# A two-layer encoder step: the opening woven from two tiles, gate row steps on later tiles

## The chip, the cores and the metric

The kernel runs on one core of one Trainium2 chip. Its engines work in parallel, each through its own list of instructions in order, and wait for each other by semaphores: TensorE (PE) multiplies matrices, VectorE (DVE) and ScalarE (ACT) work on elements, GpSimd (POOL) does some slow element work, and SyncE (SP) issues the DMA transfers. The metric is the device time of one execution in microseconds, as the median of several runs. Before the change it is 1831.57 us (1830.93 to 1833.03 in 3 runs).

## What is computed

One inference step of a two-layer streaming encoder for two request groups, a prompt of 512 positions and a sample of 32. The kernel treats them as 544 columns. Per layer, cut to what matters here:

```
xn = rmsnorm(x, g_mix)
(q_a, k_a, v_a, q_m, k_m, v_m, o_m, i_m, f_m, b_c, c_c, h_c) = jnp.split(xn @ w_in, offs, axis=-1)
o_a = diff_attn(q_a, k_a, v_a, lam, rel_bias)            # 4 heads
ig = i_m + gb[0]; lf = log_sigmoid(f_m + gb[1])          # the gates of the mLSTM
F = cumsum(lf); D = where(causal, F[t] - F[j] + ig[j], -inf)
mt = maximum(F + m, max(D)); s = (q_m k_m) * exp(D - mt)  # chunks of 64 frames
h_m = mlstm(...) ; o_c = short_conv(b_c, c_c, h_c)
x = x + concat(o_a, h_m, o_c) @ w_out
x = x + cross_attention(rmsnorm(x, g_cross), memory)
x = x + (silu(xn @ w_gate) * (xn @ w_up)) @ w_down       # xn = rmsnorm(x, g_ffn)
```

At the end stands one more RMSNorm. Outputs are both groups' results, the new keys and values, and the mLSTM and convolution states.

## The kernel before

**Units, tiles and steps.** x lies in on-chip memory as xT, features on 128 partitions, eight blocks (k = 0 to 7) of 544 columns. A projection is cut in *tiles* of 128 output features, a tile in *units* of one weight load (128 by 1024). A unit has eight *k steps*. Weights and activations are split in a high and a low part (w_hi, w_lo, xn_hi, xn_lo), and a k step does w_lo*xn_hi, w_hi*xn_lo and w_hi*xn_hi for two halves of 272 columns: six matmuls (lines 766, 768, 769), into one of two PSUM slots, proj0 and proj1, used in turn. A slot is written again only when its tile was read out ("evac").

**What sets the order.** `build_layer` writes one list of steps for a layer, and every engine walks through the same list and does its own part of each step. A step `unit` (n, a, b) does k steps a to b of unit n. At a == 0 ScalarE and VectorE also split the weights of unit n + 1 (w_hi by a copy at line 1013, w_lo by a subtraction at line 1213), unless n is in the set `early`; at the unit's end the tile is read out, on VectorE mostly. SP issues the weight loads in three buffers (`raw`), each when the split of three units earlier is done. SP too walks through the list, so a step that waits on SP holds back the weights behind it.

**The opening.** SP issues x in four transfers of two blocks, weight 0 behind the first, then constants, parameters, weights 1 and 2, the memory input (`m_in`, 1 MB) and the bias table (1 MB). ScalarE makes xn_hi (line 991) and squares (line 992) for each k, and behind k = 1 the first w_hi. VectorE makes xn_lo (line 1191), adds the squares into ssum (line 1197), and makes the first w_lo (line 1189) ahead of k = 2. The layer's first tile is `gates` (unit 0), in three pieces of 3, 3 and 2 k steps. Between them stand `norm_sum` (PE sums ssum over the partitions, line 546, and VectorE takes the inverse root) and `norm` (PE spreads the root to all partitions, lines 804 and 811, ScalarE copies it to rstd at lines 1062 and 1064).

**The row steps.** The evac of gates scales the gate values by rstd and adds biases (lines 1237 to 1243). SP then spreads them by eight small DMAs into `rows`, one row a head and chunk. From here a chain leads to the mLSTM, one piece behind each of the tiles ml 0 to 5, o 0 and o 1: `params`, `rows_scan` 0 (log-sigmoid, with ScalarE's Exp and Ln, and a running sum in six doubling steps), `rows_scan` 1 (a running maximum), `rows_last`, `rows_carry` (behind it GpSimd makes six diag products, line 1592), `rows_turn`, and `lam` (the lambda of the attention: VectorE multiplies and sums, ScalarE's Exp, three more VectorE operations). The four `mem_split` steps, which split the memory input, stand one each behind the tiles ml 2 to ml 5. Behind o 1 ScalarE takes the sigmoid of `mo`, and the mLSTM begins: `ml_score`, half of tile c, `ml_turn` (transposes, line 864), and so on. `ml_turn` writes the PSUM banks from which VectorE made w_ml (line 1446) and, after ScalarE's Exp of w_ml (line 1098), s_ml (line 1453).

Of the kernel before, what the change touches and what calls it, by code (L numbers as in the profile page):

```python
# [7 lines left out]
F32 = mybir.dt.float32  # L8
# [50 lines left out]
GATE_ROWS = (11, 9, 10)  # L59
N_IN, U_ST, LAM_C, GB, M_IN, N_PAR = 36, 38, 42, 44, 46, 50  # L60
# [37 lines left out]
def build_layer(l, units, tiles, early):  # L98
# [53 lines left out]
    steps.extend([gates[0], ("norm_sum", 0), gates[1], ("norm", 0), gates[2]])  # L152

    rows = [("params", 0), ("rows_scan", 0), ("rows_scan", 1), ("rows_last", 0), ("rows_carry", 0), ("rows_turn", 0), ("lam", 0), None]
    for n, ((kind, j), step) in enumerate(zip([("ml", n) for n in range(6)] + [("o", 0), ("o", 1)], rows)):
        steps.extend(tile(kind, j))
# [4 lines left out]
        if step:  # L161
            steps.append(step)
# [115 lines left out]
class Plan:  # L278


    def __init__(self):
        self.units, self.tiles, self.early = [], [], set()
        self.steps = [build_layer(l, self.units, self.tiles, self.early) for l in range(DEPTH)]
# [43 lines left out]
def hybrid_streaming_encoder_step(nc, dram, out):  # L327
    ctx = ExitStack()
    with ctx:
# [47 lines left out]
        one_t = sb("one_t", [P, 1])  # L377
        u_out = sb("u_out", [P, 2, 2, 2])
# [103 lines left out]
        y_done, e_out, sel_set = sem("y_done"), sem("e_out"), sem("sel_set")  # L482
# [97 lines left out]
        with nc.Block() as block:  # L580
            @block.sync
            def _(sp):
# [4 lines left out]
                load(xT[:, 0:2, :], dram["x"][:, 0:2, :], p_x[0])  # L587
                load(raw[:, 0], dram["weights"][0].rearrange("p (k c) -> p k c", c=P), raw_in[0])
                for c in range(1, KT // 2):
                    load(xT[:, 2 * c:2 * c + 2, :], dram["x"][:, 2 * c:2 * c + 2, :], p_x[c])  # L590
                load(const[:], dram["consts"], p_c)
                load(par[:], dram["params"], p_par)
                for n in range(1, RAW):
                    load(raw[:, n], dram["weights"][n].rearrange("p (k c) -> p k c", c=P), raw_in[n])
                load(m_in[:], dram["mem"], p_m)
                load(bias[:], dram["bias"], p_bias)

                for l in range(DEPTH):
# [11 lines left out]

                    def load_past(h):
# [9 lines left out]
                    for kind, j in PLAN.steps[l]:  # L621
                        if kind == "loads":
                            if l:
# [5 lines left out]
                        elif kind == "unit":  # L629
# [15 lines left out]
                            if u["kind"] == "gates":  # L645

                                sp.wait_ge(S.biased, 1)
                                for q in range(2):
                                    for h in range(H_M):
                                        load(rows[h:HC:H_M, q, :],  # L650
                                             gst[h:h + 1, q, :].rearrange("o (c t) -> o c t", c=NC_M), S.rows_spread)
# [10 lines left out]
                            if u["kind"] == "cv" and u["j"] == H_X - 1:  # L662
                                tile_read(sp, l, "cv", H_X - 1)
                                tile_read(sp, l, "cv", H_X - 2)
                                load(to("p_mem_v").rearrange("l b (t p) h d -> p (l b t) (h d)", p=P), mv[:], S.mv_stored)
                        elif kind == "rows_turn":
# [314 lines left out]
            def _(act):  # L981
                af = nc.scalar.activation
                own = [0]

                act.wait_ge(p_g, 16)
                for k in range(KT):
                    if k % 2 == 0:
                        act.wait_ge(p_x[k // 2], 16)
                    if k >= 3:
                        act.wait_ge(p_add, k - 2)  # L990
                    af(xn_hi[:, k, :], xT[:, k, :], ACT.Copy, scale=g_first[:, k:k + 1]).then_inc(p_xh, 1)
                    af(sq[:, k % 2, :] if k else ssum[:], xT[:, k, :], ACT.Square).then_inc(p_sq, 1)
                    if k == 1:
# [673 lines left out]
```

## Time and profile before

| | |
|---|---|
| median of 3 runs | 1831.57 us |
| the profiled execution | 1837.14 us |
| its span | 1835.2 us |
| PE busy | 1774.2 us, 97% |
| VectorE busy | 941.0 us, 51% |
| ScalarE busy | 592.9 us, 32% |
| chain that ended last | PE 89%, DVE 6%, ACT 2%, issue 2% |
| granted TensorE clock, mean | 0.990 |

The page of the profile gives busy times and the chain of work that ended last. The times of its views are microseconds from the span's start; outside the span lie 1.94 us of the execution. The page's slices show PE busy at 6 tenths in the first slice of 46 us and at 8 to 9 tenths or more in the others but the last. Matmuls overlap, so a row's duration is longer than the distance to the next.

### The profile page before, as it was taken

The page shows a single profiled execution, that of the slowest core. Times are in us where ns is not written, and L with a number is a line of the kernel's source. Part 1 is how long each engine was busy: PE and PEld are TensorE (multiplying, and loading weights), DVE is VectorE, ACT ScalarE, POOL GpSimd, SP SyncE. Part 2 cuts the span into 40 slices and gives each one's busy share as a digit, 9 for nine tenths or more (in the row PEclk, how much of TensorE's full clock was granted, in tenths as well). Part 3 has the DMA queues.
Part 4 walks back from the last instruction along what each step waited for, and adds up shares of the span by engine and source line. Part 5 has one row for each costly group of instructions (what it writes and reads, how often), then busy time and mean ns, then how long its engine had stood idle before and what let it go on. Part 6 is the DMA issues. An engine that isn't in the chain of part 4 may idle for free.

```text
span 1835.2 us, 33632 instructions
## 1 busy us (share of the span) xinstructions
PE 1774.2 (97%) x14360; PEld 1701.7 (93%) x14360; DVE 941.0 (51%) x2074; ACT 592.9 (32%) x1037; POOL 21.0 (1%) x22
## 2 busy tenths in 40 slices
PE   6999999999999999999999889999999999999996
PEld 6999889998899999999999888899889999999996
DVE  5674776544454434434566557755445443443444
ACT  4311344523332212212432124543333322222222
POOL 0100000000000000000010000000000000000000
PEclk9998999999999999999999999999999999999998
DMA  5222424224122222222332342242332232222232
GB/s 199 81 59 65 84 84 149 82 80 128 60 75 90 93 90 83 93 84 90 116 97 68 50 73 77 94 138 81 98 104 69 81 93 93 81 93 93 81 93 82
DMA packets 55690, 166.27 MB, mean 91 GB/s; under 512 B 10616, under 2 KB 13432, under 8 KB 55288
## 3 DMA queue, kind: packets, MB, share of 16 engines
q1 hardware_dynamic: 55544, 164.14, 29.7%
q8 instruction: 114, 1.87, 0.4%
q14 instruction: 32, 0.26, 0.0%
HBM read 152.92 MB, written 11.15 MB: 89 GB/s over the span
## 4 chain that ended last, share of the span: by engine, by line
PE 89%; DVE 6%; ACT 2%; issue 2%; another core or an unknown queue 0%; DMA 0%; DVEq 0%; SPq 0%; ACTq 0%
PE proj L766 25%; PE proj L768 24%; PE proj L769 24%; PE work L957 2%; PE work L944 2%; PE work L973 2%; DVE w_lo L1213 1%; PE proj L756 1%; PE proj L757 1%; PE proj L758 1%; PE work L921 1%; PE work L811 1%; PE work L546 1%; PE work L932 1%; PE proj L761 1%
## 5 line engine op out<-in xcount | busy, mean ns | idle before, releaser
L769 PE MATMUL proj<-xg_hi,w_hi 128*128 128x272 f32 x1664 | 445.5, 286 | 0.0
L768 PE MATMUL proj<-xg_lo,w_hi 128*128 128x272 f32 x1664 | 445.1, 286 | 0.0
L1213 DVE TENSOR_TENSOR w_lo<-raw,w_hi 128x1024 fp32r<-128x1024 f32 (+1 forms) x269 | 324.6, 1207 | 125.3 <-ACT w_hi L1013 124.5
L768 PE MATMUL proj<-xn_lo,w_hi 128*128 128x272 f32 x1376 | 375.0, 291 | 0.0
L769 PE MATMUL proj<-xn_hi,w_hi 128*128 128x272 f32 x1376 | 374.3, 291 | 0.0
L766 PE MATMUL proj<-xg_hi,w_lo 128*128 128x272 f32 x1664 | 346.3, 289 | 2.3 <-DVE w_lo L1213 2.3
L1013 ACT ACTIVATE w_hi<-raw 128x1024 fp32r<-128x1024 f32 (+1 forms) x269 | 277.6, 1036 | 169.8 <-PE proj L769 169.6
L768 PEld LDWEIGHTS proj<-xg_lo,w_hi 128*128 128x128 f32 x1664 | 312.6, 188 | 0.0
L769 PEld LDWEIGHTS proj<-xg_hi,w_hi 128*128 128x128 f32 x1664 | 312.5, 188 | 0.0
L766 PE MATMUL proj<-xn_hi,w_lo 128*128 128x272 f32 x1376 | 297.4, 298 | 13.9 <-DVE w_lo L1189 11.2
L768 PEld LDWEIGHTS proj<-xn_lo,w_hi 128*128 128x128 f32 x1376 | 263.3, 191 | 0.0
L769 PEld LDWEIGHTS proj<-xn_hi,w_hi 128*128 128x128 f32 x1376 | 262.7, 191 | 0.0
L766 PEld LDWEIGHTS proj<-xg_hi,w_lo 128*128 128x128 f32 x1664 | 259.0, 188 | 3.2 <-DVE w_lo L1213 2.8
L766 PEld LDWEIGHTS proj<-xn_hi,w_lo 128*128 128x128 f32 x1376 | 218.6, 192 | 18.9 <-DVE w_lo L1189 11.2
L768 PE MATMUL proj<-hid_lo,w_hi 128*128 128x272 f32 x704 | 189.9, 289 | 0.0
L769 PE MATMUL proj<-hid_hi,w_hi 128*128 128x272 f32 x704 | 189.1, 286 | 0.0
L1295 DVE TENSOR_TENSOR xT<-xT,proj 128x272 f32<-128x272 f32 x160 | 62.7, 434 | 233.5 <-PE proj L769 233.5
L766 PE MATMUL proj<-hid_hi,w_lo 128*128 128x272 f32 x704 | 144.4, 286 | 0.0
L768 PEld LDWEIGHTS proj<-hid_lo,w_hi 128*128 128x128 f32 x704 | 132.3, 188 | 0.0
L769 PEld LDWEIGHTS proj<-hid_hi,w_hi 128*128 128x128 f32 x704 | 132.0, 187 | 0.0
L766 PEld LDWEIGHTS proj<-hid_hi,w_lo 128*128 128x128 f32 x704 | 109.7, 188 | 0.0
L1038 ACT ACTIVATE hid_hi<-hid 128x544 fp32r<-128x544 f32 x44 | 29.0, 659 | 221.1 <-DVE hid L1304 221.1
(281 smaller groups left out, 1864.1 us busy)
## 6 DMA issues: line engine op xcount, KB each, us to landing
raw<-in_weights SPq DMA_DIRECT2D x270, 512.0 KB, 3.5
xT<-in_x SPq DMA_DIRECT2D x4, 544.0 KB, 6.1
out_k_fm<-kh SPq DMA_DIRECT2D x8, 272.0 KB, 4.2
out_y_fm<-y SPq DMA_DIRECT2D x8, 272.0 KB, 2.4
out_p_att_v<-vtok_a SPq DMA_DIRECT2D x8, 256.0 KB, 3.5
out_mk_fm<-mkT SPq DMA_DIRECT2D x8, 256.0 KB, 4.2
xkT<-in_mem_kT SPq DMA_DIRECT2D x8, 256.0 KB, 3.3
xv<-in_mem_v SPq DMA_DIRECT2D x8, 256.0 KB, 3.8
```

Of the source, the lines that this page charges most:

```text
L546: nc.tensor.matmul(bank[:, n * t:n * t + n], x[:, P * t:P * t + P], columns, start=True, stop=True)
L756: mm(o, xl[:, c], wh, start=first, stop=False)
L766: mm(pb[h][:, 0:HALF], wl, xh[:, a:b], start=first, stop=False)
L768: mm(pb[h][:, 0:HALF], wh, xl[:, a:b], start=False, stop=False)
L769: last = mm(pb[h][:, 0:HALF], wh, xh[:, a:b], start=False, stop=final)
L944: last = mm(wk[3][:, 0:m], v, aT[0:kk, job(j) % 2, m * t:m * t + m], start=(t == 0), stop=(t == nt - 1))
L957: last = mm(wk[job(j) % 2][0:m, 0:N_MEM], qc[:, r, d, q0:q0 + m], mkT[:, 2 * h + d, :] if i < NQ else xkT[:, r, d, :], start=(d == 0), sto ...
L973: last = mm(wk[3][:, 0:SEQ], mv[:, t, c:c + P], pT[:, r, t, 0:SEQ], start=(t == 0), stop=(t == 1))
L1013: af(w_hi[:, n % NHL, 0:nt, :], raw[:, n % RAW, 0:nt, :], ACT.Copy).then_inc(split_hi, 1)
L1038: af(hid_hi[:, j % HID, :], hid[:, j % 2, :], ACT.Copy).then_inc(S.hid_hi_s, 1)
L1213: v.tensor_tensor(w_lo[:, s, 0:nt, :], raw[:, r, 0:nt, :], w_hi[:, s, 0:nt, :].bitcast(F32), ALU.subtract).then_inc(split_lo, 1)
L1295: v.tensor_tensor(xT[:, j, a:b], xT[:, j, a:b], proj[s][h][:, 0:HALF], ALU.add).then_inc(slot_free[s], 1)
```

## The change

All of it is in layer 0; layer 1 keeps its order.

1. A copy of one column on ScalarE (`warm`) stands ahead of the opening's work.
2. SP issues the first two x blocks as two transfers, weight 1 behind blocks 2 and 3, weight 2 ahead of the parameters, and the memory and bias loads only at step `loads`.
3. In the opening, weights 0, 1 and 2 are split behind k = 1, 4 and 7 (`SPLIT_AT`), the last two thus ahead of their usual place. ScalarE makes xn_hi ahead of its wait for the adds, not behind it.
4. The k steps 0 to 3 of tile ml 0 stand between those of gates, one and one. All eight of gates come ahead of `norm_sum`; the other four of ml 0 and the first half of ml 1 stand between `norm_sum` and `norm`.
5. gates is copied out of PSUM by ScalarE without scaling (`gates_out`), and scaled by rstd later, in on-chip memory. The evacs of gates and ml 0 stand behind `norm` (set `held`), and so does the spread of the rows on SP.
6. Both scans stand behind ml 2, `rows_last` behind ml 4, `rows_carry` behind ml 5, `rows_turn` behind o 0, `lam` behind o 1. The `mem_split` steps stand in two pairs, behind ml 3 and o 0.

```diff
+SPLIT_AT = (1, 4, 7)
...
+    if l == 0:
+        tile("ml", 0)
+        g, m = ([("unit", (n, k, k + 1)) for k in range(KT)] for n in range(2))
+        early.update((0, 1))
+        held.update((0, 1))
+        for k in range(KT):
+            steps.extend([g[k], m[k]] if k < KT // 2 else [g[k]])
+        third = tile("ml", 1)
+        steps.extend([("gates_out", 0), ("norm_sum", 0), *m[KT // 2:], third[0], ("norm", 0), ("evac", 0), ("evac", 1), third[1]])
...
-    rows = [("params", 0), ("rows_scan", 0), ("rows_scan", 1), ("rows_last", 0), ("rows_carry", 0), ("rows_turn", 0), ("lam", 0), None]
+    rows = [[], [("rows_scan", 0)], [("rows_scan", 1)], [("rows_last", 0)], [("rows_carry", 0)], [("rows_turn", 0)], [("lam", 0)], []]
+    if l == 0:
+        rows[1:] = [[], [("rows_scan", 0), ("rows_scan", 1)], [], [("rows_last", 0)], [("rows_carry", 0)], [("rows_turn", 0)], [("lam", 0)]]
...
-        if l == 0 and 2 <= n < 2 + KT // 2:
-            steps.append(("mem_split", n - 2))
+        if l == 0 and n in (3, 6):
+            steps.extend([("mem_split", n // 3 * 2 - 2), ("mem_split", n // 3 * 2 - 1)])
...
+                for c in range(KT // 2):
+                    if c == 0:
+                        load(xT[:, 0:1, :], dram["x"][:, 0:1, :], p_x[0])
+                        load(xT[:, 1:2, :], dram["x"][:, 1:2, :], p_xodd)
+                    else:
+                        load(xT[:, 2 * c:2 * c + 2, :], dram["x"][:, 2 * c:2 * c + 2, :], p_x[c])
+                    if c < 2:
+                        load(raw[:, c], dram["weights"][c].rearrange("p (k c) -> p k c", c=P), raw_in[c])
                 load(const[:], dram["consts"], p_c)
+                load(raw[:, 2], dram["weights"][2].rearrange("p (k c) -> p k c", c=P), raw_in[2])
...
                         if kind == "loads":
-                            if l:
+                            if l == 0:
+                                load(m_in[:], dram["mem"], p_m)
+                                load(bias[:], dram["bias"], p_bias)
+                            else:
...
+                act.wait_ge(p_set, 1)
+                af(warm[:], one_t[:], ACT.Copy)
...
+                    if k in SPLIT_AT:
+                        n = SPLIT_AT.index(k)
+                        act.wait_ge(raw_in[n], 16)
+                        af(w_hi[:, n], raw[:, n], ACT.Copy).then_inc(split_hi, 1)
...
+                        elif kind == "gates_out":
+                            act.wait_ge(unit_done, 1)
+                            for h, (a, b) in enumerate(HALVES):
+                                af(gst[:, 0, a:b], proj[0][h][0:H_M, 0:HALF], ACT.Copy)
+                                af(gst[:, 1, a:b], proj[0][h][32:32 + H_M, 0:HALF], ACT.Copy).then_inc(slot_free[0], 1)
...
+                            if l == 0:
+                                tile_read(dve, l, "gates", 0)
+                                v.tensor_tensor(gst[:, 0, 0:T], gst[:, 0, 0:T], rstd[0:H_M, :], ALU.mult)
+                                settle(v.tensor_tensor(gst[:, 1, 0:T], gst[:, 1, 0:T], rstd[0:H_M, :], ALU.mult))
```

**Place 1, PE's first matmuls.** proj00 and proj01 are the halves of slot 0 (tile gates), proj10 and proj11 those of slot 1 (tile ml 0). Before:

```order
L766 MATMUL proj00<-xn_hi,w_lo 128x272
L766 MATMUL proj01<-xn_hi,w_lo 128x272
L768 MATMUL proj00<-xn_lo,w_hi 128x272
L769 MATMUL proj00<-xn_hi,w_hi 128x272
L768 MATMUL proj01<-xn_lo,w_hi 128x272
L769 MATMUL proj01<-xn_hi,w_hi 128x272
L766 MATMUL proj00<-xn_hi,w_lo 128x272
```

After:

```order
L788 MATMUL proj00<-xn_hi,w_lo 128x272
L788 MATMUL proj01<-xn_hi,w_lo 128x272
L790 MATMUL proj00<-xn_lo,w_hi 128x272
L791 MATMUL proj00<-xn_hi,w_hi 128x272
L790 MATMUL proj01<-xn_lo,w_hi 128x272
L791 MATMUL proj01<-xn_hi,w_hi 128x272
L788 MATMUL proj10<-xn_hi,w_lo 128x272
```

The second k step in PE's order is now one of ml 0, which needs the weights of unit 1.

The same stretch on VectorE. Before:

```order
L1191 SCALAR_TENSOR_TENSOR xn_lo<-xT,g_first,xn_hi 128x544 x2
L1197 TENSOR_TENSOR ssum<-ssum,sq 128x544
L1189 TENSOR_TENSOR w_lo<-raw,w_hi 128x1024
L1191 SCALAR_TENSOR_TENSOR xn_lo<-xT,g_first,xn_hi 128x544
L1197 TENSOR_TENSOR ssum<-ssum,sq 128x544
L1191 SCALAR_TENSOR_TENSOR xn_lo<-xT,g_first,xn_hi 128x544
```

After:

```order
L1220 SCALAR_TENSOR_TENSOR xn_lo<-xT,g_first,xn_hi 128x544 x2
L1225 TENSOR_TENSOR w_lo<-raw,w_hi 128x1024
L1230 TENSOR_TENSOR ssum<-ssum,sq 128x544
L1220 SCALAR_TENSOR_TENSOR xn_lo<-xT,g_first,xn_hi 128x544
L1230 TENSOR_TENSOR ssum<-ssum,sq 128x544
L1220 SCALAR_TENSOR_TENSOR xn_lo<-xT,g_first,xn_hi 128x544
L1230 TENSOR_TENSOR ssum<-ssum,sq 128x544
L1220 SCALAR_TENSOR_TENSOR xn_lo<-xT,g_first,xn_hi 128x544
L1225 TENSOR_TENSOR w_lo<-raw,w_hi 128x1024
```

The first w_lo stands ahead of the first add, and a second w_lo, that of unit 1, stands behind the fifth xn_lo.

**Place 2, VectorE between the two scans** (mk is the evac of a tile ml 2 or ml 3, the 36x64 operations are those of the rows). Before, from scan 0's last operation to the first of scan 1:

```order
L1322 TENSOR_TENSOR rows<-rows 36x32
L1213 TENSOR_TENSOR w_lo<-raw,w_hi 128x1024
L1229 SCALAR_TENSOR_TENSOR mk<-proj,rstd 128x272 x2
L1342 TENSOR_TENSOR mem_lo<-m_in,mem_hi 128x512
L1389 TENSOR_TENSOR rows<-rows 36x64
```

After, from scan 0's last operations on, and the end of scan 1 with what follows it:

```order
L1359 COPY rows<-rows 36x32
L1360 TENSOR_TENSOR rows<-rows 36x32
L1429 TENSOR_TENSOR rows<-rows 36x64
L1359 COPY rows<-rows 36x1
L1360 TENSOR_TENSOR rows<-rows 36x63
```

```order
L1359 COPY rows<-rows 36x32
L1360 TENSOR_TENSOR rows<-rows 36x32
L1431 MEMSET rown 1x36
L1246 TENSOR_TENSOR w_lo<-raw,w_hi 128x1024
L1262 SCALAR_TENSOR_TENSOR mk<-proj,rstd 128x272 x2
```

No weight split stands between the scans any more; the next one comes behind both.

**Place 3, ScalarE ahead of the mLSTM** (lam_s is lambda's Exp, mo the sigmoid, w_ml the mLSTM's Exp). Before:

```order
L1094 ACTIVATE lam_s<-lam_s 128x2
L1013 ACTIVATE w_hi<-raw 128x1024
L1030 ACT_TABLE_LOAD
L1030 ACTIVATE mo<-mo 128x1088
L1098 ACT_TABLE_LOAD
L1098 ACTIVATE w_ml<-w_ml 128x512
```

After:

```order
L1040 ACTIVATE w_hi<-raw 128x1024
L1057 ACT_TABLE_LOAD
L1057 ACTIVATE mo<-mo 128x1088
L1126 ACT_TABLE_LOAD
L1126 ACTIVATE lam_s<-lam_s 128x2
L1130 ACTIVATE w_ml<-w_ml 128x512
```

Lambda's Exp has moved from ahead of the sigmoid to behind it, next to that of w_ml.

## Rows read from the trace of the kernel before

**Rows 1.** The page, busy time, share and instructions of each engine.

```profile
PE 1774.2 (97%) x14360; PEld 1701.7 (93%) x14360; DVE 941.0 (51%) x2074; ACT 592.9 (32%) x1037; POOL 21.0 (1%) x22
```

**Rows 2.** Waits of PE, 0 to 180 us: in total, times, longest.

```profile
PE proj L766 <- DVE w_lo L1189: 11.2, 1, 11.2
PE work L546 <- DVE ssum L1197: 3.8, 1, 3.8
```

**Rows 3.** Timeline of the opening: start, us, engine line op out<-in [idle before].

```profile
5.21 1.28 ACT L991 ACT_TABLE_LOAD   x1 [5.21 <-DMA xT<-in_x]
6.50 0.75 ACT L991 ACTIVATE xn_hi<-xT,g_first 128x544 fp32r<-128x544 f32 x1
...
9.96 1.23 DVE L1189 TENSOR_TENSOR w_lo<-raw,w_hi 128x1024 fp32r<-128x1024 f32 x1
...
13.34 0.72 DVE L1197 TENSOR_TENSOR ssum<-ssum,sq 128x544 f32<-128x544 f32 x1
...
14.67 0.72 DVE L1197 TENSOR_TENSOR ssum<-ssum,sq 128x544 f32<-128x544 f32 x1
...
19.53 1.84 PE L546 MATMUL work<-ones,ssum 128*128 128x1 f32 x8 [3.83 <-DVE ssum L1197]
...
23.02 0.65 PE L766 MATMUL proj<-xn_hi,w_lo 128*128 128x272 f32 x2
...
24.38 0.65 PE L766 MATMUL proj<-xn_hi,w_lo 128*128 128x272 f32 x2
...
27.52 0.50 PE L766 MATMUL proj<-xn_hi,w_lo 128*128 128x272 f32 x2
...
27.80 0.60 ACT L1064 ACTIVATE rstd<-work 128x512 f32<-128x512 f32 x1 [1.07 <-PE work L811]
...
31.22 0.49 DVE L1242 TENSOR_SCALAR gst<-gst,par 4x544 f32<-4x544 f32 x1
```

**Rows 4.** Windows, 4 to 5 us: busy of engines, granted clock, DMA share, GB/s.

```profile
4.00:5.00 1.00, 0.00 (x0) 0.00 (x0) 0.00 (x0) 0.00 (x0) 0.00 (x0) 1.00 1.02 383
```

**Rows 5.** Timelines of SP, PE and VectorE around the row scans.

```profile
32.15 6.04 SPq L584 DMA_DIRECT2D rows<-gst  x8
...
41.16 0.42 PE L766 MATMUL proj<-xn_hi,w_lo 128*128 128x272 f32 x2
...
46.39 1.23 DVE L1213 TENSOR_TENSOR w_lo<-raw,w_hi 128x1024 fp32r<-128x1024 f32 x1
...
47.67 0.51 PE L766 MATMUL proj<-xn_hi,w_lo 128*128 128x272 f32 x2 [0.32 <-DVE w_lo L1213]
...
48.83 0.21 DVE L1389 TENSOR_TENSOR rows<-rows 36x64 f32<-36x64 f32 x1
...
51.00 1.18 DVE L1213 TENSOR_TENSOR w_lo<-raw,w_hi 128x1024 fp32r<-128x1024 f32 x1
```

**Rows 6.** Timelines of VectorE and ScalarE, lambda and the first w_ml.

```profile
74.86 0.23 DVE L1436 TENSOR_SCALAR par<-par 128x4 f32<-128x4 f32 x1 [0.27 <-ACT lam_s L1094]
...
75.24 0.15 DVE L1439 TENSOR_SCALAR lam<-lam 128x1 f32<-128x1 f32 x1
...
79.94 0.68 DVE L1446 TENSOR_TENSOR w_ml<-work,gcol 128x512 f32<-128x512 f32 x1
...
83.82 0.63 ACT L1098 ACTIVATE w_ml<-w_ml 128x512 f32<-128x512 f32 x1
```

**Rows 7.** Timelines of GpSimd's last diag product and PE's ml_score.

```profile
72.26 1.04 POOL L1592 TENSOR_TENSOR diag<-gate_lo,const 32x512 fp32r<-32x512 f32 x1
...
79.03 0.82 PE L835 MATMUL work<-diag,sel 128*128 128x512 f32 x2
```

**Rows 8.** Timeline of PE behind long waits in layer 1.

```profile
1090.59 0.47 PE L932 MATMUL work<-const,s_a 128*128 128x128 f32 x1 [4.92 <-DVE ms L1313]
...
1095.29 0.28 PE L761 MATMUL proj<-mem_hi,w_lo 128*128 128x256 f32 x1
...
1819.89 1.02 PE L546 MATMUL work<-ones,ssum 128*128 128x1 f32 x8 [2.43 <-DVE ssum L1373]
```

More of the change, by code:

```diff
@@ L95, in lay_bias, with build_layer @@
     return out
-def build_layer(l, units, tiles, early):
+def build_layer(l, units, tiles, early, held):
     steps = []
@@ L151, in build_layer @@
     gates = tile("gates", 0)
[L152 to L156 removed]
+    if l == 0:
[8 more added lines that the diff above has]
+    else:
+        steps.extend([gates[0], ("norm_sum", 0), gates[1], ("norm", 0), gates[2]])
+    rows = [[], [("rows_scan", 0)], [("rows_scan", 1)], [("rows_last", 0)], [("rows_carry", 0)], [("rows_turn", 0)], [("lam", 0)], []]
+    if l == 0:
+        rows[1:] = [[], [("rows_scan", 0), ("rows_scan", 1)], [], [("rows_last", 0)], [("rows_carry", 0)], [("rows_turn", 0)], [("lam", 0)]]
+    for n, (kind, j) in enumerate([("ml", n) for n in range(6)] + [("o", 0), ("o", 1)]):
+        if l or n > 1:
+            steps.extend(tile(kind, j))
         if n == 1:
             steps.append(("loads", 0))
[L159 to L162 removed]
+        if l == 0 and n in (3, 6):
+            steps.extend([("mem_split", n // 3 * 2 - 2), ("mem_split", n // 3 * 2 - 1)])
+        steps.extend(rows[n])
     ml = []
@@ L281, in __init__ @@
     def __init__(self):
-        self.units, self.tiles, self.early = [], [], set()
-        self.steps = [build_layer(l, self.units, self.tiles, self.early) for l in range(DEPTH)]
+        self.units, self.tiles, self.early, self.held = [], [], set(), set()
+        self.steps = [build_layer(l, self.units, self.tiles, self.early, self.held) for l in range(DEPTH)]
         self.layer_units = [1 + max(u for m, _, _, u in self.tiles if m == l) for l in range(DEPTH)]
@@ L377, in hybrid_streaming_encoder_step @@
         one_t = sb("one_t", [P, 1])
+        warm = sb("warm", [P, 1])
         u_out = sb("u_out", [P, 2, 2, 2])
@@ L609, in to, with spread_rows @@
                         return out[name][l:l + 1]
+                    def spread_rows():
+                        sp.wait_ge(S.biased, 1)
+                        for q in range(2):
+                            for h in range(H_M):
+                                load(rows[h:HC:H_M, q, :],
+                                     gst[h:h + 1, q, :].rearrange("o (c t) -> o c t", c=NC_M), S.rows_spread)
                     def load_past(h):
@@ L644, in _ @@
                                 load_memory(1)
[L645 to L651, printed above, removed]
+                            if u["kind"] == "gates" and l:
+                                spread_rows()
                             if u["kind"] == "b" and u["j"] == 1:
@@ L1044, in _ @@
                                 split(n + LA)
-                            if b == units[n]["nk"]:
+                            if b == units[n]["nk"] and n not in PLAN.held:
                                 evacuate(n)
@@ L1328, in _ @@
                                 split(n + LA)
-                            if b == units[n]["nk"]:
+                            if b == units[n]["nk"] and n not in PLAN.held:
                                 evacuate(n)
+                        elif kind == "evac":
+                            evacuate(j)
                         elif kind == "lo":
```

38 lines of the change are left out of this document (17 added, 21 removed).

## The prediction

> **What bounds the kernel now.** I read the page first: TensorE (PE) is busy nearly through the whole span [rows 1], so time can only be won where it waits or runs at its lower clock. Second, PE's waits up to 180 us: two large ones, 11.2 us for the first w_lo and 3.8 us for the last ssum add [rows 2]. The reader is to see that both belong to the opening. Third, the timeline there [rows 3]. ScalarE gets x at 5.21, loads a table for 1.28 and makes the first xn_hi at 6.50; VectorE's first w_lo runs from 9.96 to 11.19 and frees PE at 11.25. PE does three k steps, waits until 19.53, and works on at the lower level: a step, six matmuls of 272 columns, takes 24.38 - 23.02 = 1.36 us, the pitch of 1.2 GHz. From 27.52 it is at 2.4 GHz: a tile of eight steps takes 47.67 - 0.32 - 41.16 = 6.19, or 0.77 a step [rows 5].
>
> The profiled execution took 1837.14 us (span 1835.2 and 1.94 around it), 5.57 above the median of 1831.57. The sum is made in the profile's own times, and its difference applied to the median. Two compared times here can be told apart from about 0.2%, 3.7 us.
>
> **The change, part by part (layer 0 alone).**
>
> *First weights.* The tiny ScalarE copy takes the table load off the path, 6.50 - 5.21 = 1.29. The first x block is half as large. At 383 GB/s [rows 4] its 279 KB less are 0.7 us, so I take landing at 4.5; the other end is 5.21, no gain. From the first xn_hi to w_lo of unit 0 the order is unchanged, 9.96 - 6.50 = 3.46, so w_lo runs from 7.96 to 9.19 and the first gates step starts at 9.25, two microseconds early. ScalarE: Activation LUTs of the Trainium skill, section What ACT_TABLE_LOAD costs, gives a switch 1.28 of load and 1.38 of drain; the row has 1.29 in all, no drain. By the page the sum below would be 1.4 better; the row decides.
>
> *The weave.* The second step in PE's order belongs to tile ml 0 and needs w_lo of unit 1, which stands on VectorE behind the fifth xn_lo. So PE does one step, to 10.6, and waits. VectorE: the first split (pitch 1.15), three pairs of add and xn_lo at 14.67 - 13.34 = 1.33 each [rows 3], then the split, 1.23: 7.96 + 1.15 + 3.99 + 1.23 = 14.33. PE resumes at 14.39. The wait of 3.8 has only changed its place. It is longer if the fifth x row or weight 1 lands late, since each now lies behind other loads: 0 to 0.7.
>
> From 14.39 to the end of unit 2 (ml 1) stand 23 steps, the sums and the norm. How long PE stays at the lower level no row of this place shows. Nearest rows: after the wait that ended at 1090.59 the first matmuls at the higher level stand at 1095.29, 4.7 us later [rows 8]; after 19.53 the first stands at 27.52, 8.0 later [rows 3]. The weave is back-to-back matmuls as at 1090.59, so I take four low steps, 5.4 us; the other end is six, 1.2 worse. Then 19 steps at 0.77, 14.6; the sums at the higher level about 1.2 (1.02 and a short last one [rows 8]); the norm 1.6 (between 24.38 + 1.36 and 27.52 lie 1.78, part of it low). 14.4 + 5.4 + 14.6 + 1.2 + 1.6 = 37.2. Before, unit 2 ended at 41.16 [rows 5]. **Saved 3.9.**
>
> *Hidden here.* The third split and the adds end near 20.2 on VectorE, and PE asks for the sum only near 25. Four ScalarE copies free the gates' slot, under 0.6 each (a 512-column copy is 0.60 [rows 3]); the steps m4 to m7, 3.1 us, cover them. Uncovered they would cost up to 2.4, since tile ml 1 writes that slot. The roots lie beside m4 to m7 and half of ml 1, 6.2 us. On the SP queue the memory and bias loads move behind the row loads, and the weights of unit 7 behind both; that tile is four tiles away.
>
> *The slot of ml 0 (new wait).* Its PSUM values wait for rstd, and PE's unit 3 writes the same slot. After the norm: rstd, 27.80 + 0.60 - 27.52 = 0.88; then on VectorE evac of gates, two products over 544 columns (as an add, 0.72, at most; as the 0.49 row of L1242 at least) and two bias adds (0.49), then evac of ml 0, about 0.8. Together 0.88 + 1.4 + 0.9 + 0.8 = 4.0; PE has four steps, 3.1, to cover it. **Lost 0.9** (0.4 to 1.0).
>
> *Both scans in one place.* This is the costly part. Before, VectorE's scan 0 after unit 2 pushed the next w_lo back: unit 2 ended at 41.16, w_lo at 46.39 + 1.23 = 47.62, and PE waited 0.32 [rows 5]. Scan 1 stood a tile later, 51.00 - 48.83 = 2.17, and hid. Now both stand after unit 3, and w_lo of unit 5 is behind both: 8.63 after the tile's end instead of 6.46. The tile that covers it is the same 6.19. The wait is 2.5 instead of 0.3. **Lost 2.2.** Added risk: the row loads issue for 6.04 [rows 5] after the biases and must land before scan 0, now about 8 us behind the biases instead of 10. Price 0 to 0.6, taken as 0, since before it never waited there.
>
> *Lambda one tile later.* Behind unit 8 its exp is queued on ScalarE after the sigmoid with its table loads, and VectorE waits for that exp ahead of the first mLSTM score work. Before, the exp of w_ml followed the table load at once, at 83.82 [rows 6]. Now first the lambda exp (at most the 0.27 wait of L1436), VectorE's three operations (74.86 to 75.39, 0.53), and the w_ml add (0.68, formerly done at 80.62), and only then the exp: 0.27 + 0.53 + 0.68 = 1.5. PE's transposes waited there already, so **lost 1.5** (1.2 to 1.7).
>
> *GpSimd.* The row carry moves a tile later, so the six diag products have a tile less. They were done at 73.30, PE asked at 79.03 [rows 7]: slack 5.7. A tile is 6.2, and without the memory subtraction ahead of it the carry is 0.6 earlier: slack about 0.1. Taken as 0, up to 0.6 lost. GPSIMD Engine Reference of the Trainium skill, section 1 Specifications, says GpSimd shares its SBUF interfaces with VectorE and contends with operations of two SBUF inputs. No row here isolates that. A second memory subtraction now falls beside these products; by the page 0.6 us more are lost.
>
> **Sum:** 3.9 - 0.9 - 2.2 - 1.5 = -0.7 saved, that is 0.7 us slower: 1837.8 as profiled, 1832.3 as median. The opening's gain is handed back in three waits behind it.
>
> **The rivals.**
>
> *The clock falls in the wait before unit 5 (slower).* For: after a wait of 4.92 PE came back at the lower level until 1095.29 [rows 8]. Against: after one of 2.43 the eight matmuls of the sums took 1.02 at 1819.89, against 1.84 at 19.53, so it had not fallen. The new wait of 2.5 lies next to the harmless one. It decides if that wait grows by the late row loads. Price: half of 4.7 to 8.0 us, 2.3 to 4.0 more: 1834.6 to 1836.3. The upper part ends slower by over 0.2%.
>
> *A wait elsewhere goes (faster).* In layer 1 PE waited 4.92 for VectorE before 1090.59 [rows 8], and with the low stretch behind it, 2.3, it is worth 7.2. Nothing like it stands in layer 0. If it hangs on where instructions or transfers happen to fall, the shifted program may lose it: 1832.3 - 7.2 = 1825.1, if the timed runs have it at all. Against: the profile lies 5.6 above the median, so they probably have not.
>
> *The woven steps run high at once.* If PE rises right behind 14.39, four steps at 0.77 instead of 1.36 save 2.4 more: 1829.9, within 0.2%.
>
> *The change does nothing to the start*: x lands no earlier and the steps stay low as long as after 19.53: 0.7 + 1.2 more, 1834.2, within 0.2%.
>
> **How the numbers follow.** Forecast 0.70; high at once 0.07; start unchanged 0.08; clock falls 0.11; the wait elsewhere goes 0.04. The bounds of "same" are 1827.9 and 1835.2. Of the falling clock 0.08 lies above, since the price and the small losses named (0.6 for the rows, 0.6 for GpSimd) add up; 0.03 stays within. Where all the forecast's own losses meet (1.2 for the clock as well), 0.02 of its 0.70 passes the bound too. So faster 0.04, slower 0.08 + 0.02 = 0.10, same 0.86. The range reaches from the high-at-once case to the middle of the falling clock: 1829.6 to 1835.7.
>
> **What would show it.** Right: first matmul near 9.3; a PE wait of nearly 4 us for w_lo after one step; unit 3 starting late by about a microsecond for VectorE's mq; one wait of about 2.5 for w_lo before unit 5; transposes of ml_turn waiting near 1.7 for w_ml and s_ml; and the first score work at nearly the old time. Wrong: no wait before unit 5, or lambda's exp ahead of the sigmoid, would leave the gain standing; matmuls at the lower pitch behind unit 5's wait would be the slower rival.

## The result, and the profile after

The changed kernel took 1844.57 us (median of 4 runs, 1842.88 to 1847.78), the kernel before 1832.30 beside it (4 runs): a ratio of 1.0056 by the runs, 95% interval 1.0035 to 1.0076. By the medians that is 12 us, 0.67%, slower, outside the range of 1829.6 to 1835.7. Timed again on another chip with more runs (experiment 2), the same kernel was 4.6 us slower: 1.0027, 1.0013 to 1.0042. Both say slower, neither by as little as the 0.7 us of the forecast.

The profiled execution took 1847.78 us (span 1846.0 against 1835.2). Its busy line, against [rows 1], says that TensorE (PE) is 5.4 us longer busy with the same 14360 instructions, so some of the loss is no waiting at all:

```profile
PE 1779.6 (96%) x14360; PEld 1706.4 (92%) x14360; DVE 942.0 (51%) x2072; ACT 594.9 (32%) x1042; POOL 20.1 (1%) x22
```

Timeline of the changed kernel's opening, to set beside [rows 3, 5, 6, 7]; in brackets the idle time ahead and what ended it:

```profile
4.66 0.75 ACT L1015 ACTIVATE xn_hi<-xT,g_first 128x544 fp32r<-128x544 f32 x1 [2.43 <-DMA xT<-in_x]
...
7.31 1.06 ACT L1022 ACTIVATE w_hi<-raw 128x1024 fp32r<-128x1024 f32 x1 [0.17 <-DMA raw<-in_weights]
...
8.40 1.23 DVE L1225 TENSOR_TENSOR w_lo<-raw,w_hi 128x1024 fp32r<-128x1024 f32 x1 [0.99 <-ACT w_hi L1022]
...
9.68 0.82 PE L788 MATMUL proj<-xn_hi,w_lo 128*128 128x272 f32 x2 [9.68 <-DVE w_lo L1225]
...
15.01 0.82 PE L788 MATMUL proj<-xn_hi,w_lo 128*128 128x272 f32 x2 [3.60 <-DVE w_lo L1225]
...
20.61 0.66 PE L788 MATMUL proj<-xn_hi,w_lo 128*128 128x272 f32 x2
...
38.76 0.49 PE L788 MATMUL proj<-xn_hi,w_lo 128*128 128x272 f32 x2 [0.84 <-DVE mq L1260]
...
46.38 0.22 DVE L1421 SCALAR_TENSOR_TENSOR rows<-rows 36x64 f32<-36x64 f32 x1 [0.55 <-DMA rows<-gst]
...
54.13 0.52 PE L788 MATMUL proj<-xn_hi,w_lo 128*128 128x272 f32 x2 [3.10 <-DVE w_lo L1246]
...
56.05 0.66 PE L788 MATMUL proj<-xn_hi,w_lo 128*128 128x272 f32 x2
...
57.41 0.66 PE L788 MATMUL proj<-xn_hi,w_lo 128*128 128x272 f32 x2
...
78.53 1.48 DVE L1246 TENSOR_TENSOR w_lo<-raw,w_hi 128x1024 fp32r<-128x1024 f32 x1
...
79.01 1.91 POOL L1632 TENSOR_TENSOR diag<-gate_lo,const 32x512 fp32r<-32x512 f32 x1
...
81.44 0.90 PE L857 MATMUL work<-diag,sel 128*128 128x512 f32 x2 [0.27 <-issue]
...
87.34 0.63 PE L886 MATMUL work<-const,mvv 128*64 128x128 f32 x4 [0.30 <-DVE w_ml L1486]
...
88.73 0.52 PE L886 MATMUL work<-const,mvv 128*64 128x128 f32 x3 [0.76 <-DVE s_ml L1493]
```

The start is earlier (9.68, not 11.25), the wait in the weave is there (3.60), unit 3 waits for mq (0.84), and unit 5 waits 3.10 behind both scans. There the clock falls too: steps stand 57.41 - 56.05 = 1.36 apart, the pitch of 1.2 GHz, and the windows of that stretch (length, busy time of PE, PEld, DVE, ACT, POOL, granted clock, DMA share, GB/s) have 0.50 in the middle:

```profile
54.00:56.00 2.00, 1.86 (x12) 1.87 (x13) 2.00 (x6) 1.36 (x2) 0.00 (x0) 0.84 0.44 111
56.00:58.00 2.00, 2.00 (x11) 2.00 (x10) 1.12 (x1) 0.99 (x1) 0.00 (x0) 0.50 0.45 164
```

The score work starts at 81.44, not 79.03. Behind the opening PE has two more rows, against 4.92 alone in [rows 8]. "Remote" is a releaser that the profile can't name; the two VectorE rows are what PE waits for:

```profile
200.62 0.91 DVE L1593 SCALAR_TENSOR_TENSOR mq<-mq,par,work 128x32 f32<-128x32 f32 x2 [2.90 <-remote]
...
201.58 0.49 PE L966 MATMUL work<-aT,vtok_a 128*128 128x128 f32 x2 [2.97 <-DVE mq L1593]
...
1099.21 0.79 DVE L1260 TENSOR_TENSOR vh<-proj,rstd 128x272 f32<-128x272 f32 x2 [8.95 <-remote]
...
1100.19 0.47 PE L954 MATMUL work<-const,s_a 128*128 128x128 f32 x1 [6.00 <-DVE ms L1351]
```

For all kernels below one mark shows what the opening is worth: PE's second block of score products, in `before`

```profile
111.62 0.89 PE L835 MATMUL work<-diag,sel 128*128 128x512 f32 x2 [0.79 <-issue]
```

and in the changed kernel

```profile
115.11 0.90 PE L857 MATMUL work<-diag,sel 128*128 128x512 f32 x2 [0.78 <-issue]
```

so 3.5 us of the 10.8 in the span are lost by there, and 7.3 behind it, in work that the change doesn't touch. The experiments ask for both.

### The profile page after: what moved, and what is told of

Read it like the earlier page. It is cut to its first block, busy times and chain, and to the rows that moved or that the text cites. A ratio compares the mean times of both kernels' runs of the same rounds, so it can differ in the third digit from the quotient of the medians.

```text
span 1846.0 us, 33634 instructions
## 1 busy us (share of the span) xinstructions
PE 1779.6 (96%) x14360; PEld 1706.4 (92%) x14360; DVE 942.0 (51%) x2072; ACT 594.9 (32%) x1042; POOL 20.1 (1%) x22
## 4 chain that ended last, share of the span: by engine, by line
PE 89%; DVE 6%; ACT 2%; issue 2%; another core or an unknown queue 1%; DMA 0%; SPq 0%; DVEq 0%; ACTq 0%
PE proj L788 25%; PE proj L790 24%; PE proj L791 24%; PE work L979 2%; PE work L966 2%; PE work L995 2%; DVE w_lo L1246 1%; PE proj L778 1%; PE proj L779 1%; PE proj L780 1%; PE work L943 1%; PE work L833 1%; PE work L954 1%; PE work L560 1%
```

## The experiments

Each group ran on one chip, with the kernel before among its runs.

### 1. Is all of it in the opening?

Theory L says the loss is the order of the first 120 us; theory C says that most is a wait behind the small stores of the mLSTM normalizer, ahead of the "remote" rows. Two kernels leave those stores out, each of two others mends one part of the opening.

`before_no_n` and `after_no_n` (in each of the two kernels, with the store count lowered to match):

```diff
-            load(to(name + "_mlstm_n").rearrange(...), n_fin[:, n:n + 2], S.stored)
```

> The kernel before without the four stores of the mLSTM normaliser n (elements of 4 bytes, two stores a layer); these outputs are left out. Theory C (the part of the loss that the changed order does not explain, about 8 us, lies in waits of VectorE and ScalarE behind these small stores, while transfers crawl): PE's wait of 4.92 ahead of work L932 in layer 1 goes, and with it the low stretch behind it; the time falls by 2 to 7 us against the kernel before, 1825 to 1830. Rival L (all of the loss is in the order of the first 120 us): same time within 1 us, the wait of 4.92 stays, since the other stores cause it.

> The changed kernel without the same four stores, which are left out. Theory C: the waits of 2.97 (layer 0, work L966) and 6.00 (layer 1, work L954) go with what the clock lost behind them, the time falls by 6 to 10 us to 1835 to 1838, and only 3 to 5 us stay between it and the kernel before without these stores (the traces show 3.5 us lost by the first mLSTM transposes). Rival L: it stays 12 us above its counterpart, and near 1844.

Measured: 1829.33 us, ratio to before 0.9970 (0.9953 to 0.9987), and 1832.03 us, 0.9993 (0.9978 to 1.0007), with before at 1834.13. No reading rests on the profile of `before_no_n`. In the one of `after_no_n` no "remote" wait is left. 2.7 us remain between the two, a little under C's 3 to 5, and `after_no_n` lies 3 us below its range. This speaks for C and against L; how far the changed kernel fell isn't measured here, since it was not in this group.

`scans_apart` gives each scan its own place again, the second one tile later:

```diff
-        rows[1:] = [[], [("rows_scan", 0), ("rows_scan", 1)], [], [("rows_last", 0)], ...
+        rows[1:] = [[], [("rows_scan", 0)], [("rows_scan", 1)], [("rows_last", 0)], ...
```

> The changed kernel with scan 1 of the gate rows moved one tile on, behind ml 3; all else as changed. Scan 1 takes 2.17 on VectorE. Both theories: PE's wait ahead of unit 5 falls from 3.10 to about 0.9, the clock does not fall behind it (1.9 us more). By L the time falls by 4 us, to 1840.5. By C it falls by 4 us plus or minus what the late code costs or gives back when everything behind it comes earlier: between 1833 and 1843, and the difference is to be found in the waits behind the mLSTM stores.

Measured: 1835.44 us, 1.0015 (0.9999 to 1.0030). The time is 5 us below L's 1840.5 and inside C's range. The wait before the tile behind the scan is back at 0.32, as in [rows 5] (0.9 was expected), and the mark stands at 111.12, half a microsecond ahead of before:

```profile
51.68 0.52 PE L788 MATMUL proj<-xn_hi,w_lo 128*128 128x272 f32 x2 [0.32 <-DVE w_lo L1246]
```

`weave_late` starts the weave three steps later, when the second unit's low half is there:

```diff
-        for k in range(KT):
-            steps.extend([g[k], m[k]] if k < KT // 2 else [g[k]])
+        steps.extend(g[:3])
+        for k in range(KT // 2):
+            steps.extend([g[k + 3], m[k]])
+        steps.append(g[KT - 1])
```

> The changed kernel with PE's first steps in another order: three steps of gates first, then the weave of gates and ml 0; nothing else is moved. The weights of unit 1 are ready at 14.95, after four steps from 9.68, so the wait of 3.60 goes and the clock rises earlier: unit 2 ends 3 to 4.5 us earlier. What follows keeps its distance to the norm. By L the time falls by 3 to 4.5 us; by C again plus or minus what the late code does.

Measured: 1834.66 us, 1.0009 (0.9995 to 1.0023). The 3.60 wait is gone and the mark stands at 108.62, 3.0 ahead of before; yet the kernel isn't faster than before. So an opening that is 3 us better can leave the time where it was: something behind it takes as much (experiment 4 finds 2.5 of it).

### 2. The packets of the normalizer

`after_n_fm`, `before_n_fm` and `best_n_fm` write the normalizer as it lies in SBUF, one transfer of 128 rows of 16 bytes per layer; the output is put in shape on the host. `best_n_fm` also has the orders of `weave_late` and `scans_apart`, and lambda beside the row turn. `after_again` is the changed kernel as it is.

```diff
-            load(to(name + "_mlstm_n").rearrange(...), n_fin[:, n:n + 2], S.stored)
+        load(out["n_fm"][l], n_fin[:], S.stored)
```

> The changed kernel unaltered, timed again beside the kernels of this group. Theory C (most of the loss is a wait of VectorE and ScalarE behind the two small stores of the mLSTM normalizer, which the changed order happens to meet): the loss belongs to the program, ratio to before 1.005 to 1.007, a wait of 2.5 to 3.5 us of TensorE for DVE mq of layer 0 in the profile again. Rival N (the loss was of the earlier runs and not of the program): ratio 0.999 to 1.002.

> The changed kernel with one edit: the normalizer goes out as it lies in SBUF, in one transfer of 128 rows of 16 bytes per layer, in place of two transfers of 4-byte elements. All outputs are there. Theory C: the cost hangs on the number of tiny packets, so the loss goes as it went with the stores left out: 1830 to 1836 us, 8 to 13 below the changed kernel; no wait of DVE or ACT for something remote above 0.5 us near the stores of either layer, and the transfers of att_v and k behind them land in 4 to 7 us in place of 14. Rival L (the loss lies in the order of the first 120 us): stays within 2 us of the changed kernel.

> The kernel before with the same edit. Theory C: 2 to 6 us below before (its own wait of 4.92 us at the mLSTM of layer 1 goes, as with the stores left out, where the ratio was 0.997): 1826 to 1831 us. The difference of the changed kernel with this edit and this one is then what the order alone costs, 2 to 4 us. Rival L: equal to before, and the difference stays at 12.

> The changed kernel with four edits: the normalizer in one transfer per layer; the woven steps begin three positions later (g0 g1 g2 g3 m0 g4 m1 g5 m2 g6 m3 g7), so that TensorE does not wait for the second unit's low half; the two scans in two places; lambda in the place of the row turn. Theory C, with what the order costs by the trace of the changed kernel (3.6 us of wait in the weave, 3.1 us before unit 5 and 1.3 to 1.9 us of slower clock behind it, 1 us of lambda): 1824 to 1830 us, the fastest of all, 2 to 6 us below the changed kernel with the normalizer edit alone. Rival L: the order was everything, so this one gains over before, but the kernel before with the normalizer edit does not.

Measured, with before at 1833.20: `after_again` 1837.83 us, 1.0027 (1.0013 to 1.0042); `after_n_fm` 1838.85, 1.0032 (1.0015 to 1.0048); `before_n_fm` 1834.30, 1.0009 (0.9992 to 1.0027); `best_n_fm` 1831.12, 0.9984 (0.9967 to 1.0001).

The changed kernel's own loss lies between C (1.005 or more) and rival N (1.002 or less, a loss of the earlier runs): it belongs to the program, but its size changes. The wait for mq is in the profile of `after_again` again, at 2.06 us, under C's 2.5 to 3.5. C's expectation of the trace of `after_n_fm` came true and its time did not; `before_n_fm` was to fall by 2 to 6 us and did not fall; and `best_n_fm` missed its range (1824 to 1830) by 1 us. Transfers behind the stores, in the changed kernel in layer 1 (KB, and median us from issue to landing):

```profile
out_k_fm<-kh SPq DMA_DIRECT2D x1, 272.0 KB, 13.9
out_p_att_v<-vtok_a SPq DMA_DIRECT2D x1, 256.0 KB, 14.1
```

and in `after_n_fm` at the same place:

```profile
out_k_fm<-kh SPq DMA_DIRECT2D x1, 272.0 KB, 4.0
out_p_att_v<-vtok_a SPq DMA_DIRECT2D x1, 256.0 KB, 2.0
```

The "remote" waits near these stores are gone too. But PE waits elsewhere, in the mLSTM output products of layer 1, for nothing that the profile shows:

```profile
1043.28 0.40 PE L918 MATMUL work<-s_ml,v_ml 64*64 64x64 f32 x3 [6.54 <-issue]
```

(`before_n_fm` 5.22 and `best_n_fm` 5.39 and 4.60, in the same products.) Some ten microseconds ahead of it stand four transfers of conv states, 4-byte elements too, and the weights behind those crawl: in `before` the three weight loads of 124 to 160 us take 7.7 us in the median:

```profile
DMA packets 1523, 1.63 MB, mean 45 GB/s; under 512 B 1136, under 2 KB 1136, under 8 KB 1520
...
q8 instruction: 3, 0.05, 0.5%
...
raw<-in_weights SPq DMA_DIRECT2D x3, 512.0 KB, 7.7
out_p_conv<-u_out SPq DMA_DIRECT2D x2, 1.0 KB
out_s_conv<-u_out SPq DMA_DIRECT2D x2, 1.0 KB
```

So C was too narrow: each layer has two such sets of stores.

An instruction transfer can crawl as well. The line of queue q8 above gives packets, MB and the share of 16 engines' time: 0.5% of 16 times 36 us are about 1.0 us for each of three. Behind the normalizer's stores in layer 1 of `before`, from 1070 to 1080 us, one takes 3.5% of 16 times 10 us, 5.6:

```profile
q8 instruction: 1, 0.02, 3.5%
```

That an engine's wait without a named releaser is a wait for instructions is a reading of this, and not shown: no row names what ended these waits, and PE's 6.54 ended with no instruction transfer beside it.

### 3. All 4-byte stores packed

The next four kernels also write the conv states in one transfer per layer, 32 bytes for each partition. C2 widens C to all six small transfers of a layer; rival P says that packing only moves the waits.

```diff
-            for k in range(2):
-                load(to("p_conv").rearrange(...)[:, :, k], u_out[:, k, 0, :], S.stored)
-                load(to("s_conv").rearrange(...)[:, :, k], u_out[:, k, 1, :], S.stored)
+            load(out["conv_fm"][l], u_out[:], S.stored)
```

> The kernel before with one edit to its stores: the mLSTM normalizer and the conv states go out as they lie in SBUF, each in one transfer per layer with 16 and 32 bytes for each partition, in place of six transfers of 4-byte elements. All outputs are there, the opening is untouched. Theory C2 (each of these six transfers makes the transfers behind it crawl, the weights' and the instructions' among them, and an engine then waits for instructions, now at one place, now at another): the waits of 1.9, 1.8 and 2.1 us of TensorE for nothing that the profile shows, near 142 and 1040 us, and the wait of 4.92 us at 1090 all go: 1822 to 1828 us, 5 to 11 below before. Rival P (packing moves the waits but does not take them away, as packing the normalizer alone did): 1831 to 1835 us.

> The changed kernel with the same edit to its stores. Theory C2: what is left between this one and the kernel before with the edit is the opening alone, 1.3 to 3.5 us by the four profiles of the unchanged opening: 1825 to 1831 us, with no wait of 1 us of TensorE between 100 and 1800 us for instructions or remote things, and runs that lie closer together than the 10 us of the changed kernel's. Rival P: 1836 to 1840 us.

> The changed kernel with the same edit to its stores and the opening mended (woven steps three positions later, the two scans in two places, lambda in the place of the row turn). By its first profile this opening brings the first mLSTM products 5.3 us earlier than before. Theory C2: 4 to 6 us below the kernel before with the edit, 1816 to 1824 us, the fastest of all. Rival P: 1829 to 1832 us.

`rows_old_small` is `after_small` without the new places of the row steps:

```diff
-    if l == 0:
-        rows[1:] = [[], [("rows_scan", 0), ("rows_scan", 1)], [], [("rows_last", 0)], ...
```

> The changed kernel with the edit to its stores and with the row steps of layer 0 put back behind the earlier tiles (scan 0 behind the third unit's tile, scan 1 behind the next, and so on); the weave and the weight splits stay as changed. The rows land near 46.4 us and the third unit ends near 38, so TensorE would wait some 8 us at scan 0 where the changed kernel waits 3.1 us before unit 5: 3 to 8 us above the changed kernel with the store edit alone if the spreading is what the weave needs; within 1 us of it if the row steps' place does not matter; below it by 2 us if the two scans in one place were the only cost.

Measured, with before at 1834.59:

| kernel | us, median (range) | ratio to before, 95% | mark |
|---|---|---|---|
| `before_small` | 1817.16 (1815.81 to 1817.41) | 0.9906 (0.9892 to 0.9920) | 111.88 |
| `after_small` | 1822.49 (1821.57 to 1823.25) | 0.9937 (0.9923 to 0.9950) | 115.57 |
| `best_small` | 1814.14 (1812.78 to 1814.98) | 0.9891 (0.9876 to 0.9907) | 105.72 |
| `rows_old_small` | 1823.68 (1822.62 to 1824.41) | 0.9944 (0.9930 to 0.9958) | 115.90 |

The stores cost the kernel before 17 us, more than C2 had guessed, and the runs of one kernel lie within 1.6 to 2.2 us (4 to 6 runs each) where those of before spread over 8 (11 runs). Rival P falls. The conv states' rows in `before_small`, beside those of before above:

```profile
DMA packets 619, 1.79 MB, mean 50 GB/s; under 512 B 192, under 2 KB 192, under 8 KB 616
...
raw<-in_weights SPq DMA_DIRECT2D x4, 512.0 KB, 3.5
```

Behind 100 us PE has no wait over 0.8 us without a named releaser in `before_small` and `after_small`. With these waits gone the changed kernel is 5.3 us slower than the one before (medians). The putting back of the row steps cost 1.2, not 3 to 8: PE waits 5.65 instead of 2.98 us at the scans, but the transposes later wait 0.2 for s_ml instead of 0.8, and not at all for w_ml. So the old places of the row steps cost about as much as the new ones; the place of scan 1 alone is worth more, since `scans_apart` has the mark 4.0 us ahead of the changed kernel.

The marks give 115.57 - 111.88 = 3.7 of the 5.3. C2 had expected nothing more.

### 4. What is left: where the layout starts

From the first g_act of a layer (ScalarE) to the first row sum behind its feed-forward part (PE), no row of this stretch differs in its waits; its length does. The change adds a 4-byte tile, `warm`, and what is laid out behind it starts 32 bytes later in each partition of the on-chip memory. Theory A blames this address, rival I the instructions.

`after_small_64` and `best_small_64` (36 bytes for `warm`, the rest unused):

```diff
-        warm = sb("warm", [P, 1])
+        warm = sb("warm", [P, 9])
...
-                af(warm[:], one_t[:], ACT.Copy)
+                af(warm[:, 0:1], one_t[:], ACT.Copy)
```

> The changed kernel with the store edit and one more: the new tile warm, which the first activation writes, takes 36 bytes of a partition in place of 4 (the rest is unused), so that everything laid out behind it, the feed-forward operands too, starts at 144288 in each partition and not at 144256 (the kernel before: 144224). Theory A (what is left over the opening, 1.3 us in each layer's feed-forward part, comes from where its operands lie: 144256 is a multiple of 64 and the slower place): the g_act steps of both layers keep the same distance to the kernel before with the store edit from first to last, within 0.2 us in place of 1.3: 1819 to 1820.5 us, 2.0 to 3.5 below 1822.5. Rival I (it comes from the instructions, which the program has in another number and place): 1822 to 1823 us, and 1.3 us more per layer again.

> The mended opening with the store edit and with warm at 36 bytes. Theory A: 2 to 3 us below 1814.1, so 1811 to 1812.3 us, and 5 to 6 below the kernel before with the store edit. Rival I: 1813.5 to 1814.7 us.

`before_small_32` is `before_small` with an unused tile:

```diff
+        pad = sb("pad", [P, 1])
         u_out = sb("u_out", [P, 2, 2, 2])
```

> The kernel before with the store edit and an unused tile of 4 bytes where the changed kernel has warm: the layout behind it moves by 32 bytes to 144256, as in the changed kernel, and no instruction changes. Theory A: 1.3 us more in each feed-forward part, 1819 to 1820.5 us in place of 1817.2. Rival I: 1816.5 to 1817.5 us.

Measured, with before at 1835.95: `after_small_64` 1820.30 us (1818.68 to 1821.12), `before_small_32` 1819.76 (1818.57 to 1821.03), `best_small_64` 1812.35 (1810.14 to 1813.71), ratio 0.9856 (0.9829 to 0.9882).

The ends of the stretch in layer 0, in `before_small` and in `before_small_32`, which has the same instructions:

```profile
524.10 0.66 ACT L1033 ACTIVATE g_act<-g_act 128x544 f32<-128x544 f32 x1
913.14 1.10 PE L786 MATMUL work<-ssum,ones 128*128 128x512 f32 x2 [0.67 <-DVE ssum L1371]
```

```profile
521.99 0.66 ACT L1034 ACTIVATE g_act<-g_act 128x544 f32<-128x544 f32 x1
912.33 1.10 PE L787 MATMUL work<-ssum,ones 128*128 128x512 f32 x2 [0.67 <-DVE ssum L1372]
```

389.04 and 390.34 us. So for every profile (the start is that of what lies behind `warm`, in bytes):

| start of the layout | kernels | layer 0 | layer 1 |
|---|---|---|---|
| 144224 | `before`, `before_n_fm`, `before_small` | 389.04 to 389.23 | 388.55 to 388.73 |
| 144256 | changed kernel, `before_small_32`, and the other changed ones | 390.32 to 390.35 | 389.82 to 390.21 |
| 144288 | `after_small_64`, `best_small_64` | 389.64 | 389.15 |

The unused tile alone brings the 1.3 us per layer, so the layout is the cause and I falls. The rows show it in two groups of matmuls above all (behind the bar: busy us in total, mean ns of one), `before_small` and then `before_small_32`:

```profile
L764 PE MATMUL proj<-hid_hi,w_lo 128*128 128x272 f32 x704 | 144.4, 286 | 0.0
...
L766 PE MATMUL proj<-xg_lo,w_hi 128*128 128x272 f32 x1664 | 445.1, 286 | 0.0
```

```profile
L765 PE MATMUL proj<-hid_hi,w_lo 128*128 128x272 f32 x704 | 146.0, 289 | 0.0
...
L767 PE MATMUL proj<-xg_lo,w_hi 128*128 128x272 f32 x1664 | 447.2, 288 | 0.0
```

The second pair goes against A's own wording, that the operands' place decides. hid_hi is laid out behind `warm` and moves with it, but the program counts xg_lo from the end of the memory, and w_hi lies ahead of `warm`; neither moved, and these matmuls are 2.1 us longer all the same. What of the layout decides isn't shown.

A's rule (a multiple of 64 is the slower place) is only half borne out: 144288 costs 0.6 per layer, where A had expected 0.2 at most, and with three addresses no rule is shown. By the medians `before_small_32` is 2.6 above `before_small`, as the two stretches say; but these ran on two chips, and their ratios to before overlap, so the lengths of the stretch carry this point, not the times.

`best_small_64` is the fastest of all, 24 us under before and 4.8 under `before_small` (two chips; 5 to 6 were expected): the mended opening puts the mark at 104.96.

## Why the prediction was wrong, point by point

By the two profiles, before and after, as far as the mark:

| step | forecast | measured |
|---|---|---|
| first matmul earlier (part of the next) | 2.0 | 11.25 - 9.68 = 1.57 |
| unit 2 ends earlier | 3.9 | 41.16 - (38.76 - 0.84) = 3.24 |
| slot of ml 0 | lost 0.9 | lost 0.84 |
| both scans in one place | lost 2.2 | lost 3.10 - 0.32 = 2.78 |
| clock behind it | not in the sum (a rival with a chance of 0.11) | lost about 1.5 |
| GpSimd and the rest up to the score work | 0 | lost 0.53 |
| lambda | lost 1.5 | lost 1.08 |
| sum at the mark | lost 0.7 | lost 3.49 |

The rows of GpSimd and of lambda are what is left over up to the score work (81.44 - 79.03 = 2.41 late) and from there to the mark.

*First weights.* Right in kind. The first xn_hi moved from 6.50 to 4.66 (4.5 had been taken), but then ScalarE waited for weight 0 and made w_hi at 7.31 only, so that w_lo came 8.40 - 4.66 = 3.74 behind xn_hi, not 3.46: the step "the order is unchanged" overlooked that a load can become the later of two. The start moved between 8.96 and 10.81 among the profiles of changed kernels that differ nowhere before it.

*The weave.* The wait for the second unit's low half came as forecast (3.60). PE resumed at 15.01, not 14.39, since that split stood behind a later start and ran a little longer (1.40), and four steps and a part of the fifth (from 20.61) were at the lower level, inside the bounds. The 0.62 at the resumption is nearly the whole 0.66 by which the saving fell short; what is left of the other terms cancels.

*Scans and rows.* The mechanism was right, the size 0.6 low, since the rows' landing was taken as 0 and cost 0.55 (46.38).

*The clock.* The rival at 0.11 happened. Steps of 1.05, 1.36 and 1.36 us where 0.75 to 0.77 is full speed lost 0.3 + 0.6 + 0.6. The argument against it was one row, the harmless 2.43 of [rows 8]. Behind this wait of unit 5 it fell in `after` (3.10), `after_again` (2.83), `after_small` (2.98), `after_n_fm` and `after_small_64` (2.46 each), and did not in `after_no_n` (2.46) and `weave_late` (3.02). So the length of the wait alone doesn't tell, and 0.11 was far too little: five of seven.

*GpSimd.* The slack of 0.1 was used up: the last product ended at 80.92 and PE's score work began at 81.44, after an idle 0.27 (in `best_small`, where the last product takes 1.04, this idle time is gone). That product took 1.91 where another took 1.04 [rows 7], while VectorE's w_lo beside it took 1.48 instead of 1.23. The Trainium skill, GPSIMD Engine Reference, section 1 Specifications, says that the two contend when VectorE reads two SBUF inputs; the trace agrees, in both directions at this place (at 71.67 a w_lo beside another product took its usual 1.23). The prediction's "No row here isolates that" was wrong, since the trace of the kernel before has the same pair:

```profile
69.16 1.91 POOL L1592 TENSOR_TENSOR diag<-gate_lo,const 32x512 fp32r<-32x512 f32 x1
...
68.68 1.48 DVE L1213 TENSOR_TENSOR w_lo<-raw,w_hi 128x1024 fp32r<-128x1024 f32 x1
```

So a loss could have stood in the sum; PE lost 0.27 of the 0.53 in this wait, and the rest was not followed.

*Lambda.* Right in kind, 0.4 too dear: the transposes waited 0.30 + 0.76 for w_ml and s_ml, not 1.7.

*The range.* Its ends, 1829.6 and 1835.7, stand about 0.3 outside the two cases named for them (1829.9, and 1835.45 as the middle of 1834.6 and 1836.3), which changes nothing here.

*The failed step* is the one that was not written: the sum ended at the mark, and all behind it was taken to stay. Two things did not. The feed-forward parts cost 1.27 us more in each layer (390.33 - 389.06 and 389.82 - 388.55) from the start of the layout, 2.5 in every profile with its layout. And the waits behind the small stores changed: of the 10.8 us in the two spans, 3.5 + 2.5 are accounted for, and 4.8 are left. PE's waits behind 130 us are 3.1 of them: for mq 3.8 against 0.8 before, for ms 6.0 against 4.9, without a named releaser 5.5 against 6.5. Behind the wait for mq the granted clock fell as well, to 0.77 and 0.81 in two windows of 4 us from 200 us on where it was 1.00 before, which is some 1.7 us by an estimate. The rival "a wait elsewhere goes" had the place right but allowed only one sign, and a chance of 0.04; in the profile of `after_again` the same remainder is near -1.9 (span +2.6, mark +2.0, feed-forward +2.5), which fits one kernel being 12 us slower in one set of runs and 5 in another. With those stores packed the account closes: 3.7 at the mark and 1.30 + 1.26 in the feed-forward parts are 6.3, and the two spans, 1821.5 and 1815.1, differ by 6.4.

Over all profiles of the unmended opening the mark stands at 112.95 to 115.57 (six, mean 114.3), with before's opening at 111.05 to 111.88 (four, mean 111.5). The opening itself is thus 2.8 us worse, not 0.7. `best_small` shows that the idea of the opening was sound: with the weave three steps later, the scans apart and lambda earlier, it is 6 us better than before.

What stays open: why 4-byte stores slow what is queued behind them, and whether their number or their size does it; whether the waits without a named releaser are waits for instructions; why the clock fell behind some of the waits only; why the start of the layout matters. A fall of the clock inside the mLSTM of layer 1 (granted 0.79 in one window of `best_small`, 0.84 in one of `before_small_32`, with PE busy all along) costs these two profiles about 2 us and was not followed up.

## What to carry to other kernels

When a change shifts a long program by a few microseconds, look first whether some wait of the profile has no releaser in the program ("issue", "remote"): the difference between two versions may be that wait, met or missed, and it is better removed than compared. Store small states as they lie in SBUF, some bytes for each partition in one transfer, and put them in shape on the host. A new tile, however small, belongs behind the large operands in the layout, so that it moves none of them, and the length of one long stretch with equal waits in both traces shows at once whether the layout costs anything.

## What the runs showed that was not expected

Six transfers of 1 KB per layer in 4-byte elements cost the kernel before 17 us of 1834 and most of the spread of its runs; the 256 KB stores behind such a transfer land after 14 us instead of 2. The waits that follow stand some microseconds behind the stores, now on one engine and now on another, and end without a releaser that the profile names.

An unused 4-byte tile lengthens each feed-forward part by 1.3 us of 389: a matmul of hid_hi and w_lo takes 289 instead of 286 ns in the mean, and one of xg_lo, which did not move, 288 instead of 286.
